# Matmuls without use in TensorE's waits ahead of the bias, in the front of a hybrid Fourier and latent attention layer

## The diff under test

A helper issues matmuls of 128x128 weights (ones) by 512 columns of xT0 into the bank of the evacuated Fourier projection ("u", 0, 2), and nothing reads the result. 14 are issued before the wait for tile 4, 5 before that for tile 6, 6 before the wait for the shift weights, and 4 between the shift columns and the wait for shb. Ahead of the first ones stand waits for the ones and for the evacuation of that bank.

```diff
+        def run_idle(n):
+            for k in range(n):
+                e.matmul(pb(bank["u", 0, 2]), lhsT=ones_bf[:], rhs=xT[0][:, 0, :], start=True, stop=True)
+
         e.wait_ge(l_ident, 16)
         for ev in FRONT_PE:
             kind = ev[0]
             if kind == "t":
                 i = ev[1]
+                if i == 4:
+                    e.wait_ge(c_ones, 1)
+                    e.wait_ge(a_u, 2)
+                    run_idle(14)
+                if i == 6:
+                    run_idle(5)
                 e.wait_ge(v_xs if i % 2 else g_xs, i // 2 + 1)
...
             elif kind == "C":
+                run_idle(6)
                 e.wait_ge(l_sh, 16)
                 e.wait_ge(v_t, 4)
                 ada_cols(wsh, range(8), bank[ev]).then_inc(p_ada, 1)
+                run_idle(4)
                 e.wait_ge(v_shb, 1)
                 bias()
```

## The program it belongs to

```python
mod = jax.nn.silu(c) @ w_ada[l] + b_ada[l]
sh_m, sc_m, gt_m, sh_f, sc_f, gt_f = jnp.split(mod[:, None, :], 6, axis=-1)
h_lat = modulate(rms_norm(x, g_pre_mix[l]), sh_m, sc_m)     # h * (1 + scale) + shift
p_lat = h_lat @ w_in[l]                                     # (2048 x 1024) @ (1024 x 928)
u_f, q_a, kv_a, kr_raw = jnp.split(p_lat, [512, 768, 896], axis=-1)
# q_a, kv_a: low-rank queries and keys/values -> softmax attention over 2304 keys, 8 heads
# u_f: 2-D DFT over positions and channels, a linear map per group
y_lat = jnp.concatenate([four_l, attn_l], axis=-1) @ w_out[l]
x = x + gt_m * rms_norm(y_lat, g_post_mix[l])
h2 = modulate(rms_norm(x, g_pre_ffn[l]), sh_f, sc_f)
x = x + gt_f * rms_norm(swiglu(h2, w_gate[l], w_up[l], w_down[l]), g_post_ffn[l])
```

## Where the time went without the edit

| | |
|---|---|
| three timed runs | 935.74 us median, 918.11 to 993.94 |
| profiled execution | 919.24 us |
| its span, by core | 912.1 to 917.7 us |
| mean granted clock, by core | 0.983 to 0.988 |
| TensorE busy | 853.9 us, 93% |
| VectorE, ScalarE, GpSimd busy | 36%, 48%, 20% |

### Profiler output for the unedited kernel

One profiled execution on the slowest core, in us unless ns is written; L12 is line 12 of the kernel. 1 busy time (PEld: TensorE's weight loads), 2 busy tenths in 40 slices (PEclk: granted clock), 3 DMA queues, 4 the chain that ended last, 5 costly groups with the idle time before them and its releaser, 6 DMA issues.

```text
span 917.7 us, 17691 instructions; the slowest of 8 cores (912.1 to 917.7 us)
## 1 busy us (share of the span) xinstructions
PE 853.9 (93%) x6287; PEld 429.4 (47%) x6287; DVE 329.6 (36%) x559; ACT 438.2 (48%) x660; POOL 185.8 (20%) x206
## 2 busy tenths in 40 slices
PE   0749797999999999999999999999999999999997
PEld 0334243665655555555444444444444444444443
DVE  1226577872334555555543131211111221211112
ACT  4037755999999999999341111111111111111111
POOL 3044312000000432333451110013230000000332
PEclk9979999999999999999999999999999999999999
DMA  8997759356512272442999989294321564400232
GB/s 174 188 203 201 155 115 182 80 117 151 95 31 94 42 167 94 109 124 78 160 224 163 152 126 173 29 152 124 138 93 46 92 91 76 63 1 1 98 132 92
DMA packets 82516, 106.15 MB, mean 116 GB/s; under 512 B 30832, under 2 KB 60016, under 8 KB 82304
## 3 DMA queue, kind: packets, MB, share of 16 engines
q0 software_dynamic: 37792, 46.47, 33.3%
q1 hardware_dynamic: 44640, 58.55, 21.7%
HBM read 125.58 MB, written 16.78 MB: 155 GB/s over the span
## 4 chain that ended last, share of the span: by engine, by line
PE 87%; DMA 4%; issue 2%; DVE 2%; ACT 2%; POOL 1%; another core or an unknown queue 0%; SPq 0%; DVEq 0%; POOLq 0%; ACTq 0%
PE ps L872 17%; PE ps L892 17%; PE ps L877 16%; PE ps L703 13%; PE ps L727 8%; PE ps L593 6%; PE ps L794 4%; DMA win<-w_in 3%; PE ps L861 2%; PE ps L762 1%; PE ps L786 1%; ACT junk L914 1%; DMA xT<-xs 1%; PE ps L526 1%; PE ps L661 1%
## 5 line engine op out<-in xcount | busy, mean ns | idle before, releaser
L1002 ACT ACTIVATE PT<-ps 128x1024 bf16<-128x1024 f32 x230 | 228.1, 1035 | 6.5 <-PE ps L703 3.1
L872 PE MATMUL ps<-h2T,wst 128*128 128x512 bf16 x704 | 166.3, 379 | 0.2 <-ACT sg L1014 0.2
L877 PE MATMUL ps<-h2T,wst 128*128 128x512 bf16 x704 | 166.3, 379 | 0.0
L703 PE MATMUL ps<-QT,KT 96*128 96x512 bf16 x512 | 163.0, 382 | 1.5 <-ACT PT L1002 1.1
L1014 ACT ACTIVATE sg<-ps 128x512 f32<-128x512 f32 x88 | 52.6, 598 | 232.1 <-PE ps L872 232.1
L892 PE MATMUL ps<-wd,act 128*128 128x512 bf16 x704 | 152.3, 379 | 0.0
L1346 DVE TENSOR_TENSOR act<-sg,ps 128x512 bf16<-128x512 f32 x88 | 60.5, 687 | 220.3 <-PE ps L877 218.5
L727 PEld LDWEIGHTS ps<-Vt,PT 128*128 128x128 bf16 x1840 | 84.9, 97 | 57.9 <-issue 12.1
L892 PEld LDWEIGHTS ps<-wd,act 128*128 128x128 bf16 x704 | 68.9, 98 | 83.0
L877 PEld LDWEIGHTS ps<-h2T,wst 128*128 128x128 bf16 x704 | 68.9, 98 | 83.1
L872 PEld LDWEIGHTS ps<-h2T,wst 128*128 128x128 bf16 x704 | 68.7, 98 | 83.2 <-issue 0.8
(11 more groups left out here) (179 smaller groups left out, 747.8 us busy)
## 6 DMA issues: line engine op xcount, KB each, us to landing
wst<-w_gate POOLq DMA_DIRECT2D x10, 1024.0 KB, 11.1
wst<-w_up POOLq DMA_DIRECT2D x10, 1024.0 KB, 16.2
xst<-x SPq DMA_DIRECT2D x16, 512.0 KB, 9.0
wring<-w_ada POOLq DMA_DIRECT2D x4, 2048.0 KB, 15.8
p7x<-x SPq DMA_DIRECT2D x16, 512.0 KB, 4.7
x1s<-p7x SPq DMA_DIRECT2D x16, 512.0 KB, 3.4
p7x<-x1s SPq DMA_DIRECT2D x16, 512.0 KB, 3.9
out<-p7x SPq DMA_DIRECT2D x15, 512.0 KB, 2.9
```

What stands on the lines that cost most here:

```text
L703: s = e.matmul(pb(n % 5), lhsT=k_of(h, n % 18), rhs=QTl[tq][0:96, h, :], start=True, stop=True)
L872: m = e.matmul(pb(6), lhsT=wst[k % 2][0][:, kc, fi * 128:(fi + 1) * 128], rhs=h2T[tok // 512][:, kc, :], start=kc == 0, stop=kc == 7)
L877: m = e.matmul(pb(7), lhsT=wst[k % 2][1][:, kc, fi * 128:(fi + 1) * 128], rhs=h2T[tok // 512][:, kc, :], start=kc == 0, stop=kc == 7)
L1002: e.activation(out=pt_of(m)[:], in_=psum[:, n0 % 5:n0 % 5 + k, :].rearrange("p a b -> p (a b)"), func=AF.Exp).then_inc(a_exp, 1)
```

## Expected

TensorE was taken to wait on GpSimd, shift weights and VectorE until 67.33 us, then to bound at the lower clock. A 2.4 us ceiling, reduced to about 0.5 us net, took 935.74 to 935.2 us, range 914 to 938.

## Timing with the edit

The edit cost 0.96% of the run time.

The changed kernel took 934.96 us (median of 32 runs, 920.87 to 1051.14) against 920.39 us for the kernel before (median of 32), 1.6% more. The ratio by which kernels are compared here is 1.0096, with a 95% interval of 1.0062 to 1.0131, because it leaves out executions in which the cores of one die ran over 1% longer at a lower clock: slower by one per cent, under the 2% line.

The account below looks back on a forecast made before the run.

Parts of the forecast that it names:

- the added matmuls compute nothing that is used, so they can bring time only through the clock: In TensorE's four waits between 50 and 67 us: fills act only through the granted clock, at most 2.4 us.
- the clock would fall at 62 to 65 us after all: Weights still land at 63.6 us, leaving a wait over 4 us, so the clock falls later, near 62 to 65 us.
- the forecast 0.65 us: Wait for shb: last 4 fills at the lower clock take about 1.7 us in 1.05, pushing the bias back 0.65 us.
- the forecast net of 0.5 us: Whole kernel: about 0.5 us gained, under 0.1%, with the clock perhaps back about 2 us sooner and the bias 0.65 us late.
- the ceiling of 2.4 us: From 67.33 us until the clock is back near 72.1, half of 4.8 us: at most 2.4 us in 917.7.
- The lengths of the fills: In the first three waits: 14 fills take about 3.0 us, 5 about 1.1, 6 take 1.3; the first two fit.
- The rival of the prediction: Clock back no sooner, bias 0.65 us late, multiplied by transposes missing slots to some 3 us: 938.5 us; no separate chance.
- the forecast of 935.2 us: Whole kernel: time scaled from the median 935.74 us with about 0.5 us net gained; chance of within 2% 0.95.

Follow-up runs that it names:

- second repeat: The changed kernel, unedited, measured once more against the kernel before, next to two later variants: ratio 1.0040 (1.0025 to 1.0054).
- A shift behind the front alone: Kernel before plus 60 waits on a long-reached semaphore ahead of the context's key/value projection, behind the front's transposes: ratio 1.008 (1.0067 to 1.0093).

## Review

### Why the prediction was wrong

The change was forecast to gain about 0.5 us by way of TensorE's clock. It was slower: ratio 1.0096 in 32 executions each, and 1.0028 and 1.0040 when the same two kernels were measured again.

**The step that failed: "the added matmuls compute nothing that is used, so they can bring time only through the clock", with no term for what 60 more instructions cost.** The loss that every comparison has, 0.3 to 0.4%, comes from there: 60 instructions more move the points at which TensorE's next block of instructions is fetched, and fetches then fall among DMA traffic. Five kernels show it. With the added matmuls (the fills) cut from 512 to 2 columns, so that the clock fell as before, the kernel still took 1.004 of the time before. With 29 such tiny matmuls put over 20 us ahead of the four waits, and no fills, it took 1.007 (1.004 in its quickest executions). With the full fills and further tiny matmuls to 256 added instructions, it took 0.9986. With the same 256 and the fills narrow, it took 1.001. And with the full fills and only the load of w_out issued 6.4 us sooner, it took 1.001. The rest of the 1.0096, about 0.6%, is a second thing that the prediction has no term for, executions in which pairs of cores run long at a lower clock; its cause stays open (below).

That 256 added instructions bring back what 60 took fits blocks of 256: the page gives 54 instruction packets of 0.88 MB in all, 16 KB each. The places of the waits fit too: TensorE's waits for nothing visible ("issue") stand ahead of the same record of its stream in every kernel, 4284 by count, and ahead of 4540 in the two kernels with 256 instructions added. The Trainium skill, in Runtime: NRT & Kernel Launch, section Instruction fetch mechanics, says that an engine's instructions are refilled in 16 KiB blocks of 256 instructions by a DMA queue of its own. By that section the cost of a block's end is mostly hidden; in this kernel it was hidden at most of the ends and cost up to 2.56 us where the fetch began late, and the measurement decides.

**The first place, the transposes by DMA at 82 to 95 us.** In the kernels whose front is not shifted by 60 the block is fetched at 91 to 102 us, not before the projection that waits for the transposes (it starts at 90 to 96), and from their issue until then the transposes take 7.6 to 8.6 us (medians of the cores). With 60 instructions more ahead of them it is fetched at 87 to 94 us, on every core while the transposes are under way, and they take 9.2 to 9.8. In the changed kernel that is 1.7 us, on all cores. It eats what the clock gained: in the changed kernel the transposes were issued 19.2 us after the first projection behind the bias, against 20.6 before, a gain of 1.4 us that can be read at that point and is gone 9 us later. A good part of the delay can be seen: on seven of the eight cores of the changed kernel the DMA engines move almost nothing for 1.2 to 1.4 us, beginning 0.3 to 0.8 us after the start of the fetch. Core 1, where the fetch began at 90.74 us, and under it a window of the kernel before (core 3) while the same transposes are under way:

```profile
91.00:92.00 1.00, 0.00 (x0) 0.00 (x0) 1.00 (x3) 0.87 (x2) 0.70 (x1) 1.00 0.03 3
```
```profile
93.00:94.00 1.00, 0.38 (x1) 0.10 (x1) 0.97 (x2) 1.00 (x2) 0.24 (x1) 1.00 1.20 219
```

Of the 48 cores of all kernels with the fetch in this stretch, 32 have such a pause (under 25 GB/s, from 2.5 us behind the issue on) of 1 us or more; of the 32 cores without it none has one over 0.2 us. So the shift is shown as the cause at this place; why the engines pause after a fetch, and what holds the transposes on the cores without the pause, isn't known.

**The second place, attention at 250 us.** TensorE waits 1.5 to 2 us for its own instructions on five of eight cores while 2 MB of w_out are loaded at about 200 GB/s, ScalarE starves, and on three of the five the clock is at half (1.2 GHz) for the next 3.4 us. On the cores with this wait at 2.01 us the attention takes 256.4 to 256.9 us against 253.1 to 254.5 on those with none, about 3 us for one wait of 2.01. The wait is there when the fetch starts late: TensorE went on 2.2 to 2.8 us after the fetch began, at this place and at the others. On core 1 of the changed kernel it began at 249.73 us, some 8 instructions ahead of the block's end, and on core 3 of the kernel before, which has no wait, 97 instructions ahead of it. Moving the load away took the waits from five cores at up to 2.01 us to two at up to 0.92, and the attention from 256.1 to 254.3 us in the median. A shift behind the front alone brought the waits to seven cores and the attention to 256.4 us, with the front as before.

The same wait stands at 194 to 202 us on one core of the changed kernel and on four of its second repeat, up to 2.46 us. The four cores of these two profiles with both waits at 1.47 us or more take 256.6 to 260.9 us for the attention, and two of them are the slowest of the second repeat.

**The step that the clock would fall at 62 to 65 us after all, because the weights still land at 63.6 us, held on some cores and not on others.** The wait for the shift weights of 4.55 us stood in the rows of the slowest core; on the other seven, TensorE waited 0.9 to 2.2 us there before the change. In the profile of the changed kernel the wait was 0 to 1.4 us and six of eight cores kept the full clock until 89 to 92 us; the last four fills ran in 1.0 us, not 1.7, and the bias was not pushed back by the forecast 0.65 us. In the two repeats of the same kernel the clock fell to half at 61 to 66 us, for 3.4 or 6.8 us, on four and on all eight cores, and there the forecast comes true in places, as on core 4 of the second, where the fills took 1.87 us and the projection behind the bias 3.57:

```profile
62.48 1.87 PE L600 MATMUL ps<-xT,ones_bf 128*128 128x512 bf16 x4
65.04 3.57 PE L593 MATMUL ps<-xT,wp 128*128 128x512 bf16 x8
```

The clock fell on 14 cores of the three profiles, and the 13 on which TensorE still waited 1.0 to 2.7 us for these weights are among them. So the gain of 1.4 us is that of the first profile: in the repeats the transposes were issued 20.3 and 20.6 us after the first projection behind the bias, hardly sooner than the 20.6 before.

**The size of the clock's gain is between the forecast net of 0.5 us and the ceiling of 2.4 us.** With 256 instructions added and full fills the kernel took 0.9986 (0.9977 to 0.9995) of the time before, 1.3 us less; with the same 256 and narrow fills 1.001, 2.2 us apart from it, but measured in a different set of runs and with intervals that overlap. With 60 it took 1.0028 against 1.004, 1.1 us apart, and these intervals overlap too. The lengths of the fills were forecast a little short: 3.0, 1.1 and 1.3 us for the 14, 5 and 6, where the profile has 3.19, 1.24 and 1.46, and nothing hangs on that.

**The rival of the prediction gave the right side for a wrong reason:** it had the clock come back no sooner and the bias 0.65 us late, 938.5 us in all. And the forecast of 935.2 us lies beside the measured 934.96 by chance: it was scaled from 935.74, the median of three runs, where 32 runs of the kernel before have 920.39.

**What stays open:** without the long pairs of cores the ratio is 1.003 to 1.004. The rest of the 1.0096 comes from executions in which one or two pairs of neighbouring cores ran some 15 us long at a mean granted clock near 0.96: 23 of 32 times lie in their range after the change, 11 of 32 before. In the later runs executions with such a pair and 5 to 18 us more came in 3 of 12 and 0 of 4 of the change, in 1 of 6 each with narrow fills, with 29 early matmuls and with 60 late waits, in 5 of 13 of the change with w_out sooner, in 0 of 11 and 0 of 12 of the kernels with 256 instructions more, and in 1 of 58 of the kernel before. Together that is 11 of 47 with a shift of 59 or 60 instructions, with or without the fills, and 1 of 81 without it. By these counts they go along with the shift and not with the fills; but they came from several chips, the kernel before had many of them in the first set of runs, and how a shift would bring them about isn't known.

### What to carry to other kernels

An instruction is not free because the engine was idle when it ran: here 60 of them moved every later instruction within the blocks of 256 in which they are fetched, and a fetch that began late, behind a load, stopped TensorE for up to 2.56 us, some 190 us behind the edit. When a small edit costs more than it can by its own rows, look in the timeline for idle time that ends in "issue", count the engine's instructions up to it (waits at block ends stand a multiple of 256 apart), compare several cores, and repeat the edit with the added instructions brought to a whole block. Read a wait that a forecast hangs on from all cores and from more than one profile, since the slowest core's rows may be the exception.

### What the runs showed of the hardware

How long the fetch of an instruction block takes for TensorE: in all 63 waits over 0.5 us at the end of a block, in ten profiles, TensorE went on 2.2 to 2.8 us after the last fetch had begun, of which the packet of 16 KB itself took 0.9 to 1.5 us.

A stretch in which the granted clock of two neighbouring cores is 0.81 rather than 1.00 or 0.50. It was caught in the profile of the kernel before with 29 tiny matmuls added ahead of the query projection, on cores 2 and 3 (windows of core 3; the granted clock is the third figure from the end):

```profile
36.00:38.00 2.00, 2.00 (x6) 0.76 (x5) 0.01 (x1) 0.00 (x0) 0.00 (x0) 1.00 1.07 146
38.00:40.00 2.00, 2.00 (x9) 0.79 (x7) 0.00 (x0) 0.00 (x0) 0.00 (x0) 0.89 1.11 244
40.00:42.00 2.00, 2.00 (x10) 0.80 (x8) 0.00 (x0) 0.00 (x0) 0.00 (x0) 0.81 1.05 259
...
212.00:214.00 2.00, 2.00 (x34) 1.46 (x32) 1.68 (x3) 1.79 (x3) 0.00 (x0) 0.91 0.00 0
```

It begins at 39 us, some 5 us into the dense projections and ahead of the four waits, and holds to 213 us apart from the dips to half; core 3 spans 930.8 us, and the die without such a pair 915.3 to 924.0. The Trainium skill, in TensorE: Matmul & The Clock Gate, Part 1, has a peak-current limiter that sets the clock of a whole die to 13/16 once three of its cores run dense matmuls. The level agrees, 0.81; here it was on two cores of four, with cores 0 and 1 of the same die at 1.00 in that stretch but for their dips to half. By that rule more dense work in the front could trip it more often; but the kernel with all the fills and 256 added instructions has no execution with a long pair among 11, so no run here shows that.
